# Order of three steps in the retention part: the first masked scores and the first forward state on VectorE, and half a value block and a transposed output on TensorE

## The chip, the cores and the metric

The kernel runs on the 8 cores of one Trainium2 chip, the same program on each with its own data. The metric is the device time of the slowest core. Before the change the median of three runs is 1190.71 us (1190.32 to 1191.01). Every core carries 1536 tokens (12 chunks of 128 rows): cores 0 to 3 one sample of 1024 latent tokens and two prompts, cores 4 to 7 six prompts.

## What is computed

One layer of a hybrid backbone: a SwiGLU feed-forward block, a mixer, a second SwiGLU block, each behind a modulated RMS norm. The mixer is what the change touches:

```
z = h @ w_in
q, k, v, g, u, vs, gates = split(z)
of, Sf = retention_chunkwise(q, k, v, log_g[0], S0f)
ob, Sb = retention_chunkwise(flip(q), flip(k), flip(v), log_g[1], S0b)
r = norm_per_head(of + flip(ob))
ret_out = (silu(g) * r * g_ret) @ w_ret_br
sp = w_sp applied to chunks of norm(gelu(vs)) + b_sp
sg_out = (gelu(u) * sp) @ w_sg_br
y = (sigmoid(gate_r) * ret_out + sigmoid(gate_s) * sg_out) @ w_out

# one step of the chunkwise retention
scores = einsum('bhid,bhjd->bhij', qc, kc) * dmask
o = einsum('bhij,bhje->bhie', scores, vc) + einsum('bhid,bhde->bhie', qc * q_dec, S)
S = S * chunk_dec + einsum('bhjd,bhje->bhde', kc * k_dec, vc)
```

The outputs are the layer's result for prompts and samples, and the final forward and backward states of the prompts.

## The kernel before, in words

Five engine programs are written by hand and share one list of steps, the function `order`. Each engine runs through the whole list and takes up the steps that it has a function for; between engines there are counting semaphores. So the order of instructions on an engine is the order of the steps in the list, and within a step the order in its function. Tokens go in two groups, G = 0 (chunks 0 to 7) and G = 1 (chunks 8 to 11).

After the keys, values and backward states of a group come the steps of the forward pass, a software pipeline over `i`. In one turn TensorE makes the query block of chunk i (`q`, 8 matmuls of 128x512), the output of chunk i-2 (`o`, 12 matmuls of 128x256: masked scores times values, decayed queries times the forward and the backward state), transposes keys and queries of chunk i-1 (`kq`), makes its state update (`uf`), transposes the gated output of chunk i-3 (`rgT`), makes the scores of chunk i-1 (`sc`) and the gate block (`g`). VectorE rotates the queries (`q`, `qa`; lines 1640, 1641, 1650, 1651), updates the forward state (`uf`, line 1674, four instructions), decays the queries (`qd`, line 1702), masks the scores (`sc`, line 1732, the tile that the code calls Pm), makes the statistics of the output (`o`, lines 1711 to 1722) and gates it (`rg`, line 1727). ScalarE copies the transposed keys and queries out (`kq`, line 1236), makes the scaled copy of the state that TensorE reads (`uf`, line 1247), normalizes the output (`norm`, line 1255) and copies the transposed output with its gain (`rgT`, line 1265). GpSimd decays the queries for the backward direction (line 1897), weighs the keys (line 1891) and makes the reciprocal root (lines 1875, 1878).

For chunk 0 the state update of VectorE needs the copy of ScalarE at line 1247 to be done, since both read the loaded start state.

When `i` has passed the last chunk, the pipeline drains: `o` of the last chunk, `rgT` of the last but one, the value blocks of the spatial branch (`vs`, 16 matmuls of 128x512 a chunk, in two halves, each half in its own bank of PSUM), `rgT` of the last. The value block's first half uses the weights in slots 5 and 6 (group 0) or 1 and 2 (group 1), the second half the next two. The first value block of a group goes to banks 4 and 5, where the output of the last but one chunk has stood until `norm` has read it; the transposed outputs go to bank 7.

Of the kernel before, what the change touches and what calls it, by code (L numbers as in the profile page):

```python
# [168 lines left out]
def order(on):  # L169
# [115 lines left out]
    for G in range(2):  # L285
        first, last = chunks(G)[0], chunks(G)[-1]
        blocks = [(e, t) for e in range(8) for t in tiles(G)]
        for i in range(first, last + 4):
# [10 lines left out]
                on("qd", G, i - 1)  # L299
            for j, t in FILL.get(i, ()) if G else ():  # L300
                on("hid", 2, j, t)
            if first <= i - 3:
                on("rgT", G, i - 3)
            if first <= i - 2 <= last:
# [110 lines left out]
def build_program():  # L415
# [20 lines left out]
    with es:  # L436
# [221 lines left out]
        banks = Ring(8)  # L658
# [4 lines left out]
        def pe_prog(pe):  # L663
# [32 lines left out]
            def toks2(group, wname, cidx, last, *frees, at=None):  # L696
                if at is None:
                    at = (banks.i + banks.i % 2) % 8
                    banks.i += banks.i % 2 + 2
                for half in range(2):  # L700
                    b, before = banks.give(at + half, 1, group, *frees)
                    toks(group, b, before, wname + (half,), cidx, last, half == 1)
                banks.place[group] = at
# [276 lines left out]
            def rgT(G, cidx):  # L980
# [5 lines left out]
                    ins = pe.transpose(out=out[:, e * 128:(e + 1) * 128], in_=rg[:, e * 128:(e + 1) * 128], identity=identB[:])  # L986
                ins.then_inc(*m.up("pe_sum", ("rgT_ps", cidx)))

            def vs(G, cidx):
                toks2(("vs_ps", cidx), ("vs", G), cidx, cidx == chunks(G)[-1], ("gvs", cidx), at=(4, 2, 0, 6)[cidx % 4])  # L990
                banks.i = 6 if cidx in (1, 9) else 0

            def u(G, e, t):
# [84 lines left out]
                        o_ = (kk % 2) * 1024 + half * 512  # L1078
                        mm(ps[:, b + half, :], ypre_[G][:, kk, tok(G, cidx)], w[:, o_:o_ + 512], kk == 0, kk == 7, *names)

            steps = {"tab": tab, "rs": rs, "col": col, "mt": mt, "ada": ada, "T": T, "hid": hid, "seven": seven, "last7": last7, "y": y, "yp": yp, "y3": y3, "K": K, "UB": UB, "q": q, "g": g, "kq": kq, "uf": uf, "sc": sc, "o": o, "rgT": rgT, "vs": vs, "u": u, "sp": sp, "ring": ring, "gates": gates, "gates7": gates7, "W": Wo}

            def on(name, *args):
                slots.stage += 1
# [234 lines left out]
        def dve_prog(v):  # L1319
# [359 lines left out]
                state("ub_ps", cidx, n, ct_b(cidx), 1, before_b(cidx), ("Sbbf", cidx), ("Sb", cidx), *S_free(n))  # L1679

            def uf(G, cidx):
                n = n_f(cidx)
                other = [("Sb", 0)] if n == 8 else []
                state("uf_ps", cidx, n, ct_f(cidx), 0, before_f(cidx), ("Sfbf", cidx), ("Sf", cidx), *S_free(n), *other)
# [44 lines left out]
            def sc(G, cidx):  # L1729
                for w in m.need("dve", ("sc_ps", cidx), ("MT",), *([("o_ps", cidx - 1)] if cidx else [])):  # L1730
                    v.wait_ge(*w)
                v.tensor_tensor(out=Pm, in0=ps[:, banks.at(("sc_ps", cidx)), :], in1=MT[:], op=ALU.mult).then_inc(*m.up("dve_tile", ("Pm", cidx)))

            def vs(G, cidx):
                i = cidx % 2
# [509 lines left out]
```

## Time and profile before

| what | value |
|---|---|
| median of three runs | 1190.71 us |
| profiled execution | 1189.14 us |
| its span on the slowest core (core 5) | 1187.3 us |
| spans of the eight cores | 1186.0 to 1187.3 us |
| TensorE (PE) busy | 1128.9 us, 95% |
| VectorE (DVE) busy | 717.2 us, 60% |
| ScalarE (ACT) busy | 480.2 us, 40% |
| GpSimd (POOL) busy | 319.2 us, 27% |
| PE share of the chain that ended last | 84% |
| DVE share of that chain | 5% |
| granted TensorE clock | 0.998 on every core |

The span runs from the first to the last instruction of a core, in the profiled execution; about 1.8 us of that execution's time lie outside it. An engine's busy share is an average over stages, so it doesn't say where TensorE waits. A record of a matmul lasts until its result is out, so records that follow each other without a wait overlap: 16 matmuls of 128x512 start 0.22 us apart though each lasts 0.38 us.

### The profile page before, as it was taken

How to read it: one execution, taken by the hardware profiler on the slowest of the kernel's cores; microseconds unless marked ns; L12 is line 12 of the kernel's file. 1: busy time of each engine (PE TensorE's matmuls, PEld its weight loads, DVE VectorE, ACT ScalarE, POOL GpSimd, SP SyncE). 2: the span in 40 equal slices, each digit the busy share in tenths (PEclk: the TensorE clock that was granted, in tenths of full speed). 3: DMA queues.
4: the chain of work that ended last, by engine and by line, in shares of the span. 5: the costliest groups of instructions: out<-in, count | busy, mean ns of one | idle time of the engine just before them, and what ended most of it. 6: DMA issues, size and time to landing. Idle time of an engine off the chain costs nothing.

```text
span 1187.3 us, 19657 instructions; the slowest of 8 cores (1186.0 to 1187.3 us)
## 1 busy us (share of the span) xinstructions
PE 1128.9 (95%) x6482; PEld 581.8 (49%) x6482; DVE 717.2 (60%) x1302; ACT 480.2 (40%) x890; POOL 319.2 (27%) x469
## 2 busy tenths in 40 slices
PE   1699999999999989999999999999999999999996
PEld 1344666654444545545444444554444466664443
DVE  0238777762343889858555477566334567776864
ACT  1444544441322537842233264473124245451222
POOL 3312344321113024422322252332112224330122
PEclk9999999999999999999999999999999999999999
DMA  9996866834339862338997469689997737333342
GB/s 174 211 196 113 144 96 107 154 72 116 107 107 183 210 138 65 71 73 134 183 172 116 82 211 193 120 139 161 169 187 169 126 70 126 55 69 91 107 142 88
DMA packets 44018, 155.73 MB, mean 131 GB/s; under 512 B 5624, under 2 KB 5904, under 8 KB 43920
## 3 DMA queue, kind: packets, MB, share of 16 engines
q0 software_dynamic: 27312, 97.66, 50.8%
q1 hardware_dynamic: 14880, 50.53, 13.9%
q10 hardware_dynamic: 1728, 6.29, 1.4%
q8 instruction: 54, 0.88, 0.3%
q14 instruction: 44, 0.36, 0.1%
HBM read 226.93 MB, written 25.19 MB: 212 GB/s over the span
## 4 chain that ended last, share of the span: by engine, by line
PE 84%; DVE 5%; DMA 4%; issue 3%; ACT 2%; POOL 1%; DVEq 0%; SPq 0%; ACTq 0%; POOLq 0%
PE ps L670 82%; DMA sb_W<-w_all 2%; DMA sb_U<-x_in 2%; PE ps L769 1%; DVE sb_Sa L1674 0%; ACT sb_U L1236 0%; ACT sb_xn L1255 0%; DVE sb_hT L1434 0%; PE ps L950 0%; ACT sb_junk L1163 0%; POOL sb_ssq L1863 0%; DVE sb_Sb L1674 0%; PE ps L986 0%; DVE sb_W L1481 0%; POOL sb_ssq L1860 0%
## 5 line engine op out<-in xcount | busy, mean ns | idle before, releaser
L670 PE MATMUL ps<-sb_hT,sb_W 128*128 128x512 bf16 (+1 forms) x1828 | 381.4, 360 | 3.9 <-DMA sb_W<-w_all 3.6
L670 PEld LDWEIGHTS ps<-sb_hT,sb_W 128*128 128x128 bf16 x1828 | 176.9, 98 | 175.8 <-issue 13.2
L670 PE MATMUL ps<-sb_W,sb_U 128*128 128x512 bf16 x918 | 203.0, 379 | 0.2 <-DVE sb_t L1443 0.2
L670 PE MATMUL ps<-sb_W,sb_hT 128*128 128x512 bf16 x768 | 171.1, 379 | 1.1 <-DVE sb_U L1457 0.8
L1852 POOL DMA_DIRECT2D sb_W<-w_all x186 | 103.5, 562 | 253.9 <-PE ps L670 240.0
L670 PEld LDWEIGHTS ps<-sb_W,sb_U 128*128 128x128 bf16 x918 | 89.3, 98 | 105.5 <-issue 0.4
L670 PE MATMUL ps<-sb_U,sb_W 128*128 128x512 bf16 (+1 forms) x532 | 116.3, 367 | 0.6 <-DVE sb_U L1769 0.6
L670 PEld LDWEIGHTS ps<-sb_W,sb_hT 128*128 128x128 bf16 x768 | 74.0, 98 | 86.3 <-issue 2.6
L1860 POOL TENSOR_SCALAR sb_ssq<-sb_ssq 128x1 f32<-128x1 f32 x72 | 23.3, 323 | 281.4 <-ACT sb_junk L1145 111.6
L1911 POOL TENSOR_TENSOR sb_W<-sb_W 128x512 bf16<-128x512 bf16 x30 | 41.3, 1375 | 162.7 <-DVE sb_xn L1594 81.9
L670 PEld LDWEIGHTS ps<-sb_U,sb_W 128*128 128x128 bf16 x532 | 52.0, 98 | 57.4 <-issue 1.1
L1193 ACT ACTIVATE sb_tmp<-ps 128x384 f32<-128x384 f32 x60 | 29.5, 491 | 107.7 <-PE ps L670 53.8
L1145 ACT ACTIVATE sb_junk<-ps 128x1024 bf16<-128x1024 f32 x26 | 26.6, 1024 | 111.3 <-PE ps L670 111.3
L1443 DVE SCALAR_TENSOR_TENSOR sb_t<-ps,sb_ssq,sb_RG 128x1024 f32<-128x1024 f32 x17 | 21.8, 1283 | 71.7 <-POOL sb_ssq L1863 71.7
L670 PE MATMUL ps<-sb_U 128*128 128x256 bf16 (+2 forms) x296 | 50.2, 284 | 6.8 <-ACT sb_U L1236 4.2
L1457 DVE TENSOR_TENSOR sb_U<-sb_tmp,ps 128x512 bf16<-128x512 f32 x42 | 28.6, 683 | 42.5 <-PE ps L670 32.8
L1612 DVE TENSOR_TENSOR sb_U<-sb_tmp,ps 128x384 bf16<-128x384 f32 x60 | 32.9, 549 | 30.6 <-PE ps L670 30.6
L1620 DVE TENSOR_TENSOR sb_tmp<-sb_tmp,ps 128x384 f32<-128x384 f32 x60 | 33.2, 554 | 27.2 <-PE ps L670 23.5
L1863 POOL TENSOR_TENSOR sb_ssq<-sb_ssq,sb_cols 128x1 f32<-128x1 f32 x72 | 46.7, 648 | 10.7 <-POOL sb_ssq L1860 0.2
L670 PE MATMUL ps<-sb_hT,sb_U 128*128 128x384 bf16 (+1 forms) x225 | 49.3, 351 | 0.0
L1180 ACT ACTIVATE sb_tmp<-ps 128x512 f32<-128x512 f32 x42 | 24.8, 596 | 56.9 <-PE ps L670 32.1
L1138 ACT ACTIVATE sb_hT<-ps 128x1024 bf16<-128x1024 bf16 x36 | 36.5, 1019 | 26.1 <-PE ps L769 26.1
(269 smaller groups left out, 1601.0 us busy)
## 6 DMA issues: line engine op xcount, KB each, us to landing
sb_W<-w_all POOLq DMA_DIRECT2D x186, 512.0 KB, 13.2
xs<-sb_xb SPq DMA_DIRECT2D x24, 512.0 KB, 3.7
sb_xb<-xs SPq DMA_DIRECT2D x24, 512.0 KB, 5.4
sb_U<-x_in SPq DMA_DIRECT2D x12, 512.0 KB, 17.6
sb_xb<-x_in SPq DMA_DIRECT2D x12, 512.0 KB, 5.5
y_out<-sb_xb SPq DMA_DIRECT2D x11, 512.0 KB, 3.3
st_out<-sb_Sb ACTq DMA_DIRECT2D x6, 512.0 KB, 9.8
st_out<-sb_Sa ACTq DMA_DIRECT2D x5, 512.0 KB, 8.4
```

Of the source, the lines that this page charges most:

```text
L670: ins = pe.matmul(out, lhsT=lhsT, rhs=rhs, start=start, stop=stop, skip_group_check=again)
L1138: a.activation(out=hT[:, :, cidx * 128:(cidx + 1) * 128], in_=src.rearrange("p (k q) -> p k q", q=128), func=AF.Copy).then_inc(*m.up("act_ ...
L1145: a.activation(out=two(junk[:]), in_=pair(b), func=AF.Square, scale=1.0 / 32, accum_out=ssq[:, n:n + 1]).then_inc(*m.up("act_tile", ("post ...
L1180: a.activation(out=tmp3[:, i, :], in_=ps[:, banks.at(("a_ps", L, j, t)), :], func=AF.Silu).then_inc(*m.up("act_tile", ("silu", L, j, t)))
L1193: a.activation(out=held7["r1"][n % 2], in_=x, func=AF.Copy).then_inc(*m.up("act_tile", ("r1", L, n)))
L1457: v.tensor_tensor(out=hidden[:, j, t * 512:(t + 1) * 512], in0=tmp3[:, i, :], in1=ps[:, banks.at(("b_ps", L, j, t)), :], op=ALU.mult).then ...
L1612: v.tensor_tensor(out=hidden[:, j, 768 * p:768 * p + 384], in0=held7["r1"][n % 2], in1=ps[:, banks.at(("X", L, n)), 0:384], op=ALU.mult).t ...
L1620: v.tensor_tensor(out=r1, in0=r1, in1=ps[:, banks.at(("Z", L, n)), 0:384], op=ALU.add).then_inc(*m.up("dve_tile", ("c11", L, n)))
L1852: g.dma_start(out=Wt[i % NSLOT][:], in_=w_all[WIDX[key]]).then_inc(*m.up(f"w{i % NSLOT}", ("w", name), step=16))
L1860: g.tensor_scalar(out=col, in0=ssq[:, n:n + 1], scalar1=EPS, scalar2=more, op0=ALU.add, op1=ALU.add).then_inc(*m.up("pool_tile", ("eps", n)))
L1863: g.tensor_tensor(out=col, in0=col, in1=half[:, 0:1], op=ALU.pow).then_inc(*m.up("pool_tile", done))
L1911: g.tensor_tensor(out=A21, in0=A11, in1=A21, op=ALU.subtract).then_inc(*m.up("pool_tile", ("ssum", L, j, 2)))
```

## The change

In the list of steps a new step `vshalf` stands in the drain of both groups, in the turn `last + 2`, ahead of `rgT` of the last but one chunk. TensorE alone has a function for it: the first half of the first value block. The step `vs` of that chunk then makes the second half only, where it stood. On VectorE the state update of chunk 0 moves out of step `uf` to the end of step `sc`; all other chunks keep their order. No instruction is added or removed.

```diff
@@ order
+            if i == last + 2:
+                on("vshalf", G, first, 0)
             if first <= i - 3:
                 on("rgT", G, i - 3)
@@ pe_prog
+            def vshalf(G, cidx, half):
+                b, before = banks.give(4 + half, 1, ("vs_ps", cidx), ("gvs", cidx))
+                toks(("vs_ps", cidx), b, before, ("vs", G, half), cidx, False, half == 1)
+                banks.place[("vs_ps", cidx)] = 4
+
             def vs(G, cidx):
-                toks2(("vs_ps", cidx), ("vs", G), cidx, cidx == chunks(G)[-1], ("gvs", cidx), at=(4, 2, 0, 6)[cidx % 4])
+                if cidx == chunks(G)[0]:
+                    vshalf(G, cidx, 1)
+                else:
+                    toks2(("vs_ps", cidx), ("vs", G), cidx, cidx == chunks(G)[-1], ("gvs", cidx), at=(4, 2, 0, 6)[cidx % 4])
@@ dve_prog
             def uf(G, cidx):
+                if cidx:
+                    forward(cidx)
+
+            def forward(cidx):
                 n = n_f(cidx)
@@ dve_prog, sc
                 v.tensor_tensor(out=Pm, in0=ps[:, banks.at(("sc_ps", cidx)), :], in1=MT[:], op=ALU.mult).then_inc(*m.up("dve_tile", ("Pm", cidx)))
+                if cidx == 0:
+                    forward(0)
```

VectorE at the head of the forward pass of group 0, before. `sb_t1` are the query halves of the rotation, `sb_qdec` the decay of the queries, `sb_MT` the mask, `sb_Sa<-sb_xb` the first forward state:

```order
L1640 TENSOR_TENSOR sb_t1<-ps,sb_tmp3 128x512
L1641 TENSOR_TENSOR sb_t1<-ps,sb_tmp3 128x512
L1674 SCALAR_TENSOR_TENSOR sb_Sa<-sb_xb,sb_cc,ps 128x256 x4
L1702 TENSOR_TENSOR sb_U<-sb_U,sb_qdec 128x512
L1732 TENSOR_TENSOR sb_U<-ps,sb_MT 128x512
L1650 TENSOR_TENSOR sb_U<-sb_t1 128x4x64
L1651 TENSOR_TENSOR sb_U<-sb_t1 128x4x64
```

The same place after (the line numbers are those of the changed kernel):

```order
L1650 TENSOR_TENSOR sb_t1<-ps,sb_tmp3 128x512
L1651 TENSOR_TENSOR sb_t1<-ps,sb_tmp3 128x512
L1716 TENSOR_TENSOR sb_U<-sb_U,sb_qdec 128x512
L1746 TENSOR_TENSOR sb_U<-ps,sb_MT 128x512
L1684 SCALAR_TENSOR_TENSOR sb_Sa<-sb_xb,sb_cc,ps 128x256 x4
L1660 TENSOR_TENSOR sb_U<-sb_t1 128x4x64
L1661 TENSOR_TENSOR sb_U<-sb_t1 128x4x64
```

The decayed queries and the masked scores now stand ahead of the four state instructions; the last two rows, the rotated queries of chunk 1, keep their place behind all of them.

TensorE in the drain of group 0, before. The first two rows end the output of chunk 7; `sb_identB` marks transposes, here the gated output of chunk 6; `sb_W5` to `sb_W8` are the weights of the value block:

```order
L670 MATMUL ps<-sb_Sfbf,sb_U 128x256
L670 MATMUL ps<-sb_U 128x256
L986 MATMUL ps<-sb_identB,sb_U 128x128 x8
L670 MATMUL ps<-sb_W5,sb_hT 128x512 x4
L670 MATMUL ps<-sb_W6,sb_hT 128x512 x4
L670 MATMUL ps<-sb_W7,sb_hT 128x512 x4
L670 MATMUL ps<-sb_W8,sb_hT 128x512 x4
```

The same place after:

```order
L672 MATMUL ps<-sb_Sfbf,sb_U 128x256
L672 MATMUL ps<-sb_U 128x256
L672 MATMUL ps<-sb_W5,sb_hT 128x512 x4
L672 MATMUL ps<-sb_W6,sb_hT 128x512 x4
L988 MATMUL ps<-sb_identB,sb_U 128x128 x8
L672 MATMUL ps<-sb_W7,sb_hT 128x512 x4
L672 MATMUL ps<-sb_W8,sb_hT 128x512 x4
```

Eight matmuls of the value block have gone ahead of the eight transposes. The drain of group 1 changes in the same way, with slots 1 to 4.

## Rows read from the trace of the kernel before

**Rows 1.** Waits of TensorE from 500 us on: us in total, times, longest.
```profile
PE ps L986 <- DVE sb_U L1727: 1.5, 2, 0.9
```

**Rows 2.** Timeline, first forward chunk: start us, us, engine, line, operation, count, [idle before].
```profile
438.12 1.15 POOL L1897 TENSOR_TENSOR sb_U<-sb_U,sb_qdec 128x512 bf16<-128x512 bf16 x1 [2.72 <-ACT sb_U L1236]
438.12 0.38 PE L670 MATMUL ps<-sb_U 128*128 128x128 bf16 x4 [0.83 <-ACT sb_U L1236]
438.72 1.89 PE L670 MATMUL ps<-sb_W,sb_hT 128*128 128x512 bf16 x8 [0.22 <-DVE sb_t L1641]
439.23 1.04 POOL L1891 TENSOR_TENSOR sb_U<-sb_U,sb_kd 128x512 bf16<-128x512 bf16 x1
439.29 1.65 DVE L1674 SCALAR_TENSOR_TENSOR sb_Sa<-sb_xb,sb_cc,ps 128x256 f32<-128x256 f32 x4 [0.71 <-ACT sb_Sfbf L1247]
440.86 0.42 DVE L1702 TENSOR_TENSOR sb_U<-sb_U,sb_qdec 128x512 bf16<-128x512 bf16 x1
441.19 0.68 DVE L1732 TENSOR_TENSOR sb_U<-ps,sb_MT 128x512 bf16<-128x512 f32 x1
...
442.02 0.27 PE L670 MATMUL ps<-sb_U 128*128 128x256 bf16 x1 [1.41 <-DVE sb_U L1732]
...
442.13 0.42 DVE L1651 TENSOR_TENSOR sb_U<-sb_t 128x256 bf16<-128x256 f32 x1
...
443.36 0.61 PE L950 MATMUL ps<-sb_identB,sb_U 128*128 128x128 bf16 x8
```

**Rows 3.** Timeline, two places where VectorE and GpSimd read SBUF together.
```profile
431.16 1.04 POOL L1891 TENSOR_TENSOR sb_U<-sb_U,sb_kd 128x512 bf16<-128x512 bf16 x1 [5.93 <-PE ps L670]
431.46 1.01 DVE L1650 TENSOR_TENSOR sb_U<-sb_t 128x256 bf16<-128x256 f32 x1
...
578.99 1.39 POOL L1934 TENSOR_TENSOR sb_W<-sb_W 128x512 bf16<-128x512 bf16 x1 [12.06 <-DVE sb_U L1787]
...
580.07 0.86 DVE L1824 TENSOR_TENSOR sb_U<-sb_tmp 128x512 bf16<-128x512 f32 x1
580.35 1.59 POOL L1937 TENSOR_TENSOR sb_U<-sb_W,sb_U 128x512 bf16<-128x512 bf16 x1
```

**Rows 4.** Timeline, a later chunk, its output on TensorE last, and one row of the drain.
```profile
488.56 1.15 POOL L1897 TENSOR_TENSOR sb_U<-sb_U,sb_qdec 128x512 bf16<-128x512 bf16 x1 [2.01 <-ACT sb_U L1236]
488.72 3.62 PE L670 MATMUL ps<-sb_W,sb_hT 128*128 128x512 bf16 x16
489.24 0.49 DVE L1721 TENSOR_SCALAR sb_rn<-sb_mv 128x4 f32<-128x4 f32 x1
...
491.62 0.68 DVE L1732 TENSOR_TENSOR sb_U<-ps,sb_MT 128x512 bf16<-128x512 f32 x1
...
492.45 0.27 PE L670 MATMUL ps<-sb_U 128*128 128x256 bf16 x1
...
503.89 0.17 DVE L1721 TENSOR_SCALAR sb_rn<-sb_mv 128x4 f32<-128x4 f32 x1
```

**Rows 5.** Timeline, drain of group 0.
```profile
498.71 1.93 ACT L1255 ACTIVATE sb_xn<-ps,sb_rn 128x256 f32<-128x256 f32 x4
...
500.82 0.27 PE L670 MATMUL ps<-sb_Sfbf,sb_U 128*128 128x256 bf16 x1
...
500.93 0.27 PE L670 MATMUL ps<-sb_U 128*128 128x256 bf16 x1
...
502.11 0.61 PE L986 MATMUL ps<-sb_identB,sb_U 128*128 128x128 bf16 x8 [0.91 <-DVE sb_U L1727]
```

**Rows 6.** Timeline, drain of group 1.
```profile
786.96 0.27 PE L670 MATMUL ps<-sb_U 128*128 128x256 bf16 x1
...
787.81 0.61 PE L986 MATMUL ps<-sb_identB,sb_U 128*128 128x128 bf16 x8 [0.58 <-DVE sb_U L1727]
...
788.51 2.17 ACT L1265 ACTIVATE sb_U<-ps,sb_cols 128x128 bf16<-128x128 bf16 x8 [1.26 <-PE ps L986]
...
791.50 1.02 ACT L1255 ACTIVATE sb_xn<-ps,sb_rn 128x256 f32<-128x256 f32 x2 [0.82 <-POOL sb_rn L1878]
```

More of the change, by code:

```diff
@@ L1079, in Wo @@
                         mm(ps[:, b + half, :], ypre_[G][:, kk, tok(G, cidx)], w[:, o_:o_ + 512], kk == 0, kk == 7, *names)
-            steps = {"tab": tab, "rs": rs, "col": col, "mt": mt, "ada": ada, "T": T, "hid": hid, "seven": seven, "last7": last7, "y": y, "yp": yp, "y3": y3, "K": K, "UB": UB, "q": q, "g": g, "kq": kq, "uf": uf, "sc": sc, "o": o, "rgT": rgT, "vs": vs, "u": u, "sp": sp, "ring": ring, "gates": gates, "gates7": gates7, "W": Wo}
+            steps = {"tab": tab, "rs": rs, "col": col, "mt": mt, "ada": ada, "T": T, "hid": hid, "seven": seven, "last7": last7, "y": y, "yp": yp, "y3": y3, "K": K, "UB": UB, "q": q, "g": g, "kq": kq, "uf": uf, "sc": sc, "o": o, "rgT": rgT, "vs": vs, "vshalf": vshalf, "u": u, "sp": sp, "ring": ring, "gates": gates, "gates7": gates7, "W": Wo}
             def on(name, *args):
```

## The prediction

> **What bounds the kernel.** Read first the busy shares and the chain that ended last, in the table of the profile: TensorE is busy 95% of the span and holds 84% of the chain, at full granted clock. Next the waits of TensorE alone, then the timeline at those that the change touches. There are three. At the first forward chunk TensorE stands 1.41 us until the masked scores are there [rows 2]; in the two drains it stands 0.9 and 0.58 us until VectorE has gated the output that is to be transposed [rows 1, 5, 6]. A microsecond taken from TensorE's queue at these places is one of the whole time if no other engine is late next. From 500 us on its other waits are on VectorE, ScalarE or both, for work that TensorE itself released shortly before, and none is on a load, so what is gained should move along to the end.
>
> One correction to the waits. Matmul records overlap: 16 of 128x512 take 3.62 us and 8 take 1.89 [rows 2, 4], so 8 more cost 1.73 us, 0.216 each; the outputs' matmuls start 0.11 apart [rows 5]. A stall costs the time from when the next matmul could have started, not from when the last one's record ended. By this the three stalls are larger. First chunk: the 8 matmuls at 438.72 let the next start at 438.72 + 1.73 = 440.45, and it starts at 442.02: 1.57 us. Drain 0: 500.93 + 0.11 = 501.04 to 502.11: 1.07. Drain 1: 786.96 + 0.11 = 787.07 to 787.81: 0.74.
>
> **First chunk.** The moved work is six VectorE instructions in another order; nothing else moves with them, no DMA, and no wait is new. Before, VectorE is free at 439.29 - 0.71 = 438.58 and waits for ScalarE's copy of the start state; then four state instructions (start to next start 440.86 - 439.29 = 1.57), the decayed queries (441.19 - 440.86 = 0.33), the mask, done at 441.87; TensorE starts the output 0.15 later, so 0.15 is the price of a signal [rows 2]. After, the decayed queries can be taken up at 438.58. But at 438.12 to 439.27 GpSimd works on its own decayed queries, two inputs out of SBUF as well, and here the two engines exclude each other. The row that shows it: a VectorE sum that takes 0.41 elsewhere begins at 431.46, lasts 1.01 and ends at 432.47, 0.27 behind the end of GpSimd's instruction at 432.20 [rows 3]. I apply that: the decayed queries end at 439.27 + 0.27 = 439.54. The mask starts 0.09 before its predecessor's end (441.19 against 440.86 + 0.42 = 441.28), so at 439.45, and ends at 440.13; the scores' own matmuls are done at 438.50 [rows 2]. TensorE could start the output at 440.28, and gets to it at 440.45. The stall of 1.57 is gone whole, at this point.
>
> What is late next is the rotation of the queries of chunk 1, which stands behind the state now as before. From the mask's start to the start of its last instruction it was 442.13 - 441.19 = 0.94 [rows 2]; now the state's 1.57 come between: 439.45 + 0.94 + 1.57 = 441.96, done at 442.38, and TensorE can transpose these queries at 442.53. Before, it started the transposes at 443.36, the four of the keys first; four of 128x128 take 0.38 and eight take 0.61 [rows 2], so four more cost 0.23 and the queries' part began at 443.59. The gain that remains is 443.59 - 442.53 = **1.06 us**, and TensorE waits about half a microsecond at the queries. Everything behind (ScalarE's copy, the scores of chunk 1) starts from there.
>
> Bounds. Above: without the exclusion the mask starts at 438.91, the rotation is done at 441.84 and TensorE doesn't wait for it: 1.57. Below: if GpSimd's next instruction (at 439.23, to 440.27) also goes ahead of the waiting VectorE, everything is 1.00 later, the queries' part comes at 443.53, and the gain is 0.06. The second place of rows 3 speaks for VectorE having its turn between two: its product waits from 580.07, ends at 580.93, and GpSimd's instruction, in its queue from 580.35, needs 1.59 us, ending 1.01 behind it. So I take the middle, 1.06.
>
> The Trainium skill states the rule as a lock ("SBUF — State Buffer", section "Who interferes with whom"): VectorE with two inputs in SBUF and a GpSimd instruction that reads SBUF share one read port, and whoever comes first holds it for its whole instruction. By it the gain is 1.06, without it 1.57; the trace agrees, with the 1.01 us of rows 3.
>
> Does it last through the chunks? VectorE is here only 442.55 - 442.38 = 0.17 ahead of before, TensorE 1.06, so VectorE has lost 0.89 against it. Chunks 6 and 7 have no room for that: the output of chunk 6 starts at 492.45, 0.15 behind its mask's end at 492.30, though the 16 matmuls before would have let it start at 488.72 + 16 x 0.216 = 492.18 [rows 4]. What makes up for it is the same exclusion: the small instruction of line 1721 lasts 0.49 and ends at 489.73, with GpSimd's at 489.71, where it takes 0.17 beside an idle GpSimd [rows 4]. GpSimd's instruction follows TensorE's transposes, so it comes 1.06 sooner, and VectorE gets back up to 0.32 a chunk until it is in step again, after three of the five chunks between. I count no loss.
>
> **Drains.** Eight matmuls of the value block, 1.73 us, fill the stall and the same eight are missing behind; no instruction and no load is added. Their weights have been there since well before the pass. They need bank 4, free when ScalarE has normalized the output of the last but one chunk: 498.71 + 1.93 + 0.15 = 500.79 against 501.04 [rows 5]. The transposes then start at 501.04 + 1.73 = 502.77, behind the gated output, which made them start at 502.11: no stall. Gain **1.07**. In drain 1 they start at 787.07 + 1.73 = 788.80, 0.99 later than now, and the gain is **0.74**. The wait that could be new is ScalarE's: its eight copies of line 1265 follow the transposes by 0.70, so 789.50 to 791.67, and line 1255 behind them began at 791.50 after an idle 0.82 [rows 6]. It starts some 0.09 later. Behind it hang the last gated output, a table load and the first activations of value blocks, but TensorE reaches the last transposes 9 us behind the first, and the later value blocks are waited for by ScalarE, not the other way round. In drain 0 the delay is 0.66, under an equal room. I count nothing. If the records are taken at their face (0.91 and 0.58), the two drains give 1.49 in place of 1.81.
>
> **Sum.** 1.06 + 1.07 + 0.74 = 2.87 us of the profiled execution's 1189.14: 1186.27. That execution lies 1.57 under the median of 1190.71; the same step from the median gives 1187.84, so **1187.9**. Bounds of the sum: 0.06 + 1.49 = 1.55 (1189.2) and 1.57 + 1.81 = 3.38 (1187.3).
>
> **Rivals.**
> - *The lag stays (13%).* If VectorE doesn't get its 0.89 back before chunk 6, TensorE waits there, and of the first term 0.17 remain: 0.17 + 1.81 = 1.98, so 1188.7. For it: no room in chunks 6 and 7. Against: the 0.32 of line 1721. GpSimd going first (0.06 + 1.81, 1188.8) shows nearly the same time and is counted in.
> - *No exclusion (8%).* 3.38, 1187.3. Against it stand both places of rows 3.
> - *Given back later (14%).* Somewhere behind, TensorE waits for something that doesn't follow from its own work (a load in a crowded stretch, or ScalarE's tail of a drain); half or more of 2.87 is lost: about 1189.6. For it: loads fill the DMA engines right behind the first drain. Against it: these loads are released by TensorE's own progress, and no wait on one is recorded there.
> - *Slower (3%).* TensorE's head start brings GpSimd's decayed queries (1.15) onto VectorE's gating of line 1727, which has two inputs in SBUF, in every chunk from 1 to 6. If each of the six chunks loses half of the 1.15, that is 3.5 against the gain of 2.87: about 1191.3. It decides from the point where GpSimd starts before the gating has ended. Now it starts 0.7 ahead of line 1721 [rows 4], which stands behind the gating and the eight instructions of the statistics, and I move it by 0.9 at most.
> - *My forecast:* 62%.
>
> **How the numbers follow.** About 0.2% (2.4 us, so below 1188.3) is what a measurement of this kernel can tell from no change. The forecast is only 0.5 us beyond it. Of my 62%, some 49 fall beyond when half a microsecond of scatter between sets of runs is allowed; with the 8 of no exclusion and 1 of the others, 58% faster, 39% the same, 3% slower. The range from 1186.7 to 1189.6 takes in both bounds of the sum and the middle of "given back".
>
> **What would show it.** In the changed trace: no wait before the first output; decayed queries of about 0.96 us (438.58 to 439.54) ahead of the mask; a wait of TensorE of about half a microsecond inside the transposes behind the first output; line 1721's counterpart shorter in chunks 1 to 3 and back to about 0.49 later; the drains' transposes with no idle before them, between 8 and 24 value matmuls; the counterpart of line 1255 in drain 1 with no idle ahead. The forecast is wrong if the first chunk gives under 0.6, if a wait for masked scores grows in chunks 6 or 7, or if TensorE's sum of waits behind 530 us rises.

## The result: about 3 us faster, and the profile after

| | before | after |
|---|---|---|
| median of all 13 runs each | 1191.01 us | 1188.06 us |
| ratio | | 0.9975, 95% interval 0.9967 to 0.9984 |
| profiled execution | 1189.14 us | 1187.87 us, span 1186.0 |

The kernel is faster by more than can be confused with no change; 1187.9 had been forecast. Runs that were disturbed (one die at a lower clock; here one of 13 before and three of 13 after, all at 1325 us or more) are left out of the ratios, here and below.

The two profiled executions are only 1.27 us apart. The changed one had a worse start: its scores of chunk 0 begin at 439.66 us, 1.54 later than before [rows 2], because of waits for weights ahead of the change (28.9 us in all up to there, before 26.6). So nothing below is read from absolute times. I measure on TensorE, from one instruction of it to a later one (S0 to S7: the scores of chunks 0 to 7 of group 0, the `128x128 bf16 x4` row of the matmul line):

| stretch on TensorE, us | before | after | gain |
|---|---|---|---|
| S0 to S1 | 7.17 | 6.12 | 1.05 |
| S1 to S2 | 8.59 | 8.70 | -0.11 |
| S2 to S3 | 8.86 | 8.88 | -0.02 |
| S3 to S7 | 33.01 | 33.01 | 0 |
| S7 to the first `u` matmul, behind the first two value blocks of group 0 | 13.71 | 12.65 | 1.06 |
| last output of group 1 to its last transposes | 9.93 | 9.19 | 0.74 |
| sum | | | 2.72 |

Where a text below says "first value block" as the end of a stretch, it means this same `u` matmul (`ps<-sb_hT,sb_W`, 509.46 us before and 509.02 after).

Two rows of the page of the kernel after, TensorE's busy time and the shares of the chain that ended last. The chain stands as before. The busy time of 1122.3 us against 1128.9 is no gain: 88 matmul records are missing on this core (6394 of 6482), as they are on cores 0 and 6 of the profile before, and the cores that have all of them show 1127.9 to 1129.1 us after. Line numbers are higher by 2 to 16 in the new text: 672 is 670, 988 is 986, 1265 is 1255, 1651 is 1641, 1684 is 1674, 1716 is 1702, 1735 is 1721, 1741 is 1727, 1746 is 1732.

```profile
PE 1122.3 (95%) x6394; PEld 581.4 (49%) x6482; DVE 717.6 (61%) x1302; ACT 479.2 (40%) x890; POOL 318.9 (27%) x469
...
PE 84%; DVE 5%; DMA 4%; issue 3%; ACT 2%; POOL 1%; DVEq 0%; ACTq 0%; SPq 0%; POOLq 0%
```

The waits of TensorE from 500 us on, kernel after (total, times, longest):

```profile
PE ps L672 <- DVE sb_Sfbf L1527: 1.1, 1, 1.1
PE ps L672 <- DVE sb_U L1467: 0.8, 1, 0.8
PE ps L672 <- issue: 0.7, 4, 0.2
PE ps L771 <- DVE sb_Sa L1684: 0.7, 1, 0.7
```

The entry that led this list, 1.5 us in two waits for line 1727 [rows 1], is gone. The waits for other engines are as before. The entry "issue" (0.7 us in four) is new on this core but not made by the change: it stands with the same numbers on cores 0 and 6 of the profile before, and both times only on cores that lack the 88 records. A gap where a record is missing looks like a wait.

The first forward chunk, timeline of the kernel after, engine by engine (start, us, engine, line; idle before it in brackets). It answers to [rows 2]:

```profile
439.66 0.38 PE L672 MATMUL ps<-sb_U 128*128 128x128 bf16 x4 [0.83 <-ACT sb_U L1246]
440.26 1.89 PE L672 MATMUL ps<-sb_W,sb_hT 128*128 128x512 bf16 x8 [0.22 <-DVE sb_t L1651]
441.99 0.27 PE L672 MATMUL ps<-sb_U 128*128 128x256 bf16 x1
...
443.30 0.39 PE L952 MATMUL ps<-sb_identB,sb_U 128*128 128x128 bf16 x4
444.08 0.38 PE L952 MATMUL ps<-sb_identB,sb_U 128*128 128x128 bf16 x4 [0.39 <-DVE sb_U L1661]
...
440.03 1.06 DVE L1716 TENSOR_TENSOR sb_U<-sb_U,sb_qdec 128x512 bf16<-128x512 bf16 x1
441.02 0.68 DVE L1746 TENSOR_TENSOR sb_U<-ps,sb_MT 128x512 bf16<-128x512 f32 x1
441.62 1.64 DVE L1684 SCALAR_TENSOR_TENSOR sb_Sa<-sb_xb,sb_cc,ps 128x256 f32<-128x256 f32 x4
...
443.52 0.41 DVE L1661 TENSOR_TENSOR sb_U<-sb_t 128x256 bf16<-128x256 f32 x1
...
439.66 1.16 POOL L1913 TENSOR_TENSOR sb_U<-sb_U,sb_qdec 128x512 bf16<-128x512 bf16 x1 [2.72 <-ACT sb_U L1246]
440.77 1.22 POOL L1907 TENSOR_TENSOR sb_U<-sb_U,sb_kd 128x512 bf16<-128x512 bf16 x1
```

What to see: the output starts at 441.99, straight behind the eight matmuls (440.26 + 8 x 0.216 = 441.99). VectorE's decayed queries begin while GpSimd's are under way, last 1.06 us and end at 441.09, 0.27 behind GpSimd's end at 440.82; then mask, state, rotation. The transposes wait in their middle, 0.39 by the records and 444.08 - (443.30 + 0.23) = 0.55 by starts, for the rotated queries. That is the wait that took the place of 1.57 us.

The drains, kernel after, answering to [rows 5] and [rows 6]:

```profile
501.66 1.89 PE L672 MATMUL ps<-sb_W,sb_hT 128*128 128x512 bf16 x8
503.39 0.61 PE L988 MATMUL ps<-sb_identB,sb_U 128*128 128x128 bf16 x8
...
504.10 2.17 ACT L1275 ACTIVATE sb_U<-ps,sb_cols 128x128 bf16<-128x128 bf16 x8 [1.93 <-PE ps L988]
506.42 0.56 ACT L1265 ACTIVATE sb_xn<-ps,sb_rn 128x256 f32<-128x256 f32 x1 [0.16 <-POOL sb_rn L1894]
...
788.35 0.61 PE L988 MATMUL ps<-sb_identB,sb_U 128*128 128x128 bf16 x8
...
789.05 2.17 ACT L1275 ACTIVATE sb_U<-ps,sb_cols 128x128 bf16<-128x128 bf16 x8 [2.25 <-PE ps L988]
791.06 0.62 ACT L1265 ACTIVATE sb_xn<-ps,sb_rn 128x256 f32<-128x256 f32 x1
```

Neither row of transposes has an idle in brackets. ScalarE's copies follow each by 0.70, as before, and what stands behind them is not late by anything that counts: the normalization of drain 1 starts 4.55 us behind the start of the last output matmul (786.51), before it was 4.54 [rows 6].

The small loss, chunk 1 to 2. First the kernel after, GpSimd, VectorE, ScalarE and TensorE, then the same places before:

```profile
448.96 1.04 POOL L1907 TENSOR_TENSOR sb_U<-sb_U,sb_kd 128x512 bf16<-128x512 bf16 x1
...
449.03 1.26 DVE L1716 TENSOR_TENSOR sb_U<-sb_U,sb_qdec 128x512 bf16<-128x512 bf16 x1
...
449.11 1.93 ACT L1265 ACTIVATE sb_xn<-ps,sb_rn 128x256 f32<-128x256 f32 x4 [2.44 <-POOL sb_rn L1894]
...
451.29 0.27 PE L672 MATMUL ps<-sb_U 128*128 128x256 bf16 x1
...
454.03 0.61 PE L988 MATMUL ps<-sb_identB,sb_U 128*128 128x128 bf16 x8 [0.39 <-DVE sb_t L1651]
```

```profile
448.08 1.31 POOL L1891 TENSOR_TENSOR sb_U<-sb_U,sb_kd 128x512 bf16<-128x512 bf16 x1
...
448.08 0.41 DVE L1702 TENSOR_TENSOR sb_U<-sb_U,sb_qdec 128x512 bf16<-128x512 bf16 x1
...
448.22 1.93 ACT L1255 ACTIVATE sb_xn<-ps,sb_rn 128x256 f32<-128x256 f32 x4 [2.04 <-POOL sb_rn L1878]
...
450.69 0.27 PE L670 MATMUL ps<-sb_U 128*128 128x256 bf16 x1
```

Two things differ. VectorE's decayed queries of chunk 1 last 1.26 in place of 0.41: GpSimd's key product had started 0.07 us ahead of them. The rotation sum two instructions behind them, which GpSimd's product had held up before, gives back 0.24 of that (0.65 before, 0.41 after). And the output of chunk 1 starts 451.29 - 445.78 = 5.51 us behind S1, before 450.69 - 445.29 = 5.40. The experiments say whether the first is the cause of the second.

### The profile page after: what moved, and what is told of

Same layout as the page of the kernel before. It is cut to its first block, busy times and chain, and to the rows that moved or that the text cites. A ratio compares the mean times of both kernels' runs of the same rounds, so it can differ in the third digit from the quotient of the medians.

```text
span 1186.0 us, 19567 instructions; the slowest of 8 cores (1184.6 to 1186.0 us)
## 1 busy us (share of the span) xinstructions
PE 1122.3 (95%) x6394; PEld 581.4 (49%) x6482; DVE 717.6 (61%) x1302; ACT 479.2 (40%) x890; POOL 318.9 (27%) x469
## 4 chain that ended last, share of the span: by engine, by line
PE 84%; DVE 5%; DMA 4%; issue 3%; ACT 2%; POOL 1%; DVEq 0%; ACTq 0%; SPq 0%; POOLq 0%
PE ps L672 82%; DMA sb_W<-w_all 2%; DMA sb_U<-x_in 2%; PE ps L771 1%; DVE sb_hT L1444 1%; ACT sb_U L1246 1%; DVE sb_Sa L1684 1%; PE ps L952 0%; DVE sb_t L1782 0%; ACT sb_junk L1173 0%; POOL sb_ssq L1879 0%; ACT sb_U L1241 0%; DVE sb_W L1491 0%; POOL sb_ssq L1876 0%; PE ps L988 0%
## 5 line engine op out<-in xcount | busy, mean ns | idle before, releaser
L672 PE MATMUL ps<-sb_hT,sb_W 128*128 128x512 bf16 (+1 forms) x1798 | 376.6, 359 | 7.9 <-DMA sb_W<-w_all 5.4
L672 PE MATMUL ps<-sb_W,sb_hT 128*128 128x512 bf16 x747 | 168.6, 379 | 2.2 <-DVE sb_U L1467 0.8
L1155 ACT ACTIVATE sb_junk<-ps 128x1024 bf16<-128x1024 f32 x26 | 26.6, 1023 | 111.3 <-PE ps L672 111.3
```

Source lines behind the costliest of these rows:

```text
L672: ins = pe.matmul(out, lhsT=lhsT, rhs=rhs, start=start, stop=stop, skip_group_check=again)
L1155: a.activation(out=two(junk[:]), in_=pair(b), func=AF.Square, scale=1.0 / 32, accum_out=ssq[:, n:n + 1]).then_inc(*m.up("act_tile", ("post ...
```

## The experiments

All are edits of the kernel after. S0 to S1, S1 to S3 and S0 to S7 are stretches of group 0 as above; "drain 0" and "drain 1" are the last two rows of that table. The first two rows here are for reference. Statistics first, mask first + keys late and the two kernels of the last section ran on another chip, where the kernel before takes 1189.53 us and not 1190.7 to 1190.8; ratios are always to the kernel before on the same chip. In the two kernels with the gate half, eight matmuls (1.73 us) stand ahead of the scores that otherwise stand behind them, so their S7 is a later point of the work: they are compared by the whole stretch from S0 to the first `u` matmul, given in their section.

| kernel | ratio to before [95%] | S0-S1 | S1-S3 | S0-S7 | drain 0 | drain 1 |
|---|---|---|---|---|---|---|
| before | 1 | 7.17 | 17.45 | 57.63 | 13.71 | 9.93 |
| after | 0.9975 [0.9967, 0.9984] | 6.12 | 17.58 | 56.71 | 12.65 | 9.19 |
| scores only | 0.9990 [0.9979, 1.0000] | 6.12 | 17.57 | 56.70 | 13.70 | 9.93 |
| drains only | 0.9984 [0.9975, 0.9993] | 7.17 | 17.45 | 57.62 | 12.65 | 9.19 |
| mask first | 0.9969 [0.9957, 0.9981] | 5.60 | 17.58 | 56.18 | 12.64 | 9.19 |
| rotation first | 0.9979 [0.9970, 0.9988] | 5.57 | 18.17 | 56.75 | 12.64 | 9.19 |
| keys late | 0.9973 [0.9963, 0.9983] | 6.12 | 17.58 | 56.71 | 12.64 | 9.19 |
| full block | 0.9988 [0.9978, 0.9998] | 6.12 | 17.57 | 56.70 | 12.64 | 9.81 |
| gate half | 0.9971 [0.9960, 0.9982] | 6.28 | 18.28 | 57.16 | 11.40 | 9.19 |
| gate half + keys late | 0.9960 [0.9945, 0.9975] | 6.28 | 17.75 | 56.68 | 11.27 | 9.19 |
| statistics first | 0.9978 [0.9968, 0.9988] | 6.12 | 17.46 | 56.59 | 12.64 | 9.18 |
| mask first + keys late | 0.9970 [0.9958, 0.9982] | 5.60 | 17.58 | 56.18 | 12.65 | 9.19 |

### Scores only, drains only: is the gain the sum of its parts?

Scores only: the half value block is not taken ahead. Drains only: the state of chunk 0 stays ahead of the mask.

```
-            if i == last + 2:
-                on("vshalf", G, first, 0)
...
             def vs(G, cidx):
-                if cidx == chunks(G)[0]:
-                    vshalf(G, cidx, 1)
-                else:
+                if True:
```
```
             def uf(G, cidx):
-                if cidx:
-                    forward(cidx)
+                forward(cidx)
...
-                if cidx == 0:
-                    forward(0)
```

> Only the VectorE part of the change: decayed queries and mask of chunk 0 ahead of the first forward state; both drains as before. Yardsticks on TensorE's timeline, before and changed kernel: scores of chunk 0 to scores of chunk 1 7.17 and 6.12 us; scores of chunk 0 to scores of chunk 7 57.63 and 56.71; scores of chunk 7 to the first u matmul (drain 0) 13.71 and 12.65; last output to last transposes (drain 1) 9.93 and 9.19. Theory (the three parts add up, each where it stands): 6.12, 56.71, 13.71, 9.93, and 0.9 to 1.05 us less in all, ratio 0.9992. Rival (the head start of the first chunk is absorbed before the end, and what the changed kernel gained came from the drains): ratio 1.000 although the first yardstick shows 6.12.

> Only the two drains are changed; VectorE's order at the first chunk is as before. Theory by start intervals: yardsticks 7.17, 57.63, 12.64 and 9.19, and 1.07 + 0.74 = 1.81 us less in all, ratio 0.9985. Rival, by the recorded idle times: 0.91 + 0.58 = 1.49, yardsticks 12.80 and 9.35, ratio 0.9987. Rival, ScalarE's tail eats drain 1: 9.19 there, but the idle of TensorE behind it grows by as much, and 1.07 in all.

Measured: 1189.9 and 1188.93 us beside 1190.82 of before on the same chip (medians of all runs). The yardsticks add to a hundredth: the first part is 1.05 less 0.12 (57.63 - 56.70 = 0.93), the second 1.06 + 0.74. The times alone say less: the interval of scores only reaches 1.0000. The drains are worth what starts say and not what records say: 9.93 - 9.19 = 0.74, where the record of the wait had 0.58 [rows 6]. And the loss of 0.13 behind S1 belongs to VectorE's order alone: S1 to S3 is 17.57 with it and 17.45 without.

### Mask first: is the 1.06 made of GpSimd's turn at SBUF?

```
             def qd(G, cidx):
+                if cidx:
+                    decay(cidx)
+
+            def decay(cidx):
...
                 if cidx == 0:
+                    decay(0)
                     forward(0)
```

> The changed kernel, and for chunk 0 VectorE masks the scores first, then decays the queries, then updates the state. Theory (VectorE's decayed queries wait behind GpSimd's product because both read two operands from SBUF; the mask reads PSUM and doesn't wait): the mask starts at the end of the query rotation's products (within 0.1 us), the decayed queries last about 0.41 in place of 1.06, the state starts about 0.5 earlier, TensorE's wait at the queries of chunk 1 (0.39) goes; first yardstick 5.6 in place of 6.12, 0.3 to 0.5 us less in all than the changed kernel, ratio to before 0.9972. Rival (the 1.06 us belong to the instruction or to its wait for ScalarE, not to GpSimd): the decayed queries last 1.06 here too, the state starts no earlier, the first yardstick stays at 6.1 and the ratio at 0.9975.

Timeline of this kernel, VectorE's mask and decayed queries and GpSimd's key product:

```profile
441.19 0.69 DVE L1750 TENSOR_TENSOR sb_U<-ps,sb_MT 128x512 bf16<-128x512 f32 x1
441.80 0.42 DVE L1720 TENSOR_TENSOR sb_U<-sb_U,sb_qdec 128x512 bf16<-128x512 bf16 x1
441.81 1.30 POOL L1912 TENSOR_TENSOR sb_U<-sb_U,sb_kd 128x512 bf16<-128x512 bf16 x1
```

The mask reads PSUM and runs beside GpSimd; the decayed queries start 0.6 behind the mask, are first this time, by 0.01 (0.42), and GpSimd's product lasts 1.30. S0 to S1 falls by 0.52 to 5.60, as expected: the 0.55 for which TensorE still waited at the queries is all but gone, and the bound of 1.57 for a first chunk without GpSimd's turn is reached (7.17 - 5.60).

### Rotation first: would the rotated queries do better ahead of the state?

The state of chunk 0 moves behind the rotation of chunk 1's queries.

```
                     rope_add(qrot_(cidx), cidx, ("q_read", cidx), ("qrot", cidx), ...)
+                if cidx == 1:
+                    forward(0)
...
-                if cidx == 0:
-                    forward(0)
```

> The changed kernel, and VectorE rotates the queries of chunk 1 ahead of the first forward state, so that the state is the last of the four. Theory: the rotation's first sum meets GpSimd's key product (its next instruction) and waits for its end, lasting about 0.8 in place of 0.41; TensorE has no wait at the queries of chunk 1, but the state now ends about 0.5 us behind the point where TensorE wants its bank for the state update of chunk 1: first yardstick 6.0 to 6.2, no better than the changed kernel, ratio 0.9975. Rival (only the order behind the mask matters, GpSimd doesn't): the rotation is done early, the state ends 0.2 behind, first yardstick 5.8, ratio 0.9973.

Timeline of TensorE in this kernel:

```profile
444.67 0.60 PE L672 MATMUL ps<-sb_U 128*128 128x256 bf16 x4 [0.42 <-DVE sb_Sa L1684]
...
445.57 0.38 PE L672 MATMUL ps<-sb_U 128*128 128x128 bf16 x4 [0.31 <-ACT sb_U L1246]
...
451.69 0.27 PE L672 MATMUL ps<-sb_U 128*128 128x256 bf16 x1 [0.56 <-ACT sb_xn L1265]
```

A miss in the small, right in the sum. TensorE does wait 0.42 for the state, but this wait lies inside the one for ScalarE's copy, which shrinks from 0.88 to 0.31; so S0 to S1 is 5.57. It is lost one chunk later: S1 to S2 is 9.30 in place of 8.70, where the output of chunk 1 waits 0.56 for ScalarE's line 1265. This is the first sight of the wait that turns out to be the cause of most of the 0.13.

### Keys late: is the 0.13 the collision of the decayed queries?

GpSimd's key product of chunks 3 to 7 waits until VectorE has gated an earlier output. (The rows and stretches of this run are those of core 5.)

```
                 frees = [("ub_ps", cidx)] if cidx - 2 < chunks(G)[0] else [("uf_ps", cidx - 2)]
+                if G == 0 and cidx > 2:
+                    frees.append(("rg", cidx - 3))
```

> The changed kernel, and in group 0 GpSimd's weighted keys of a chunk wait until VectorE has gated the output three chunks before, so that they no longer start together with VectorE's decayed queries. Aimed at the part that the forecast missed: in the changed kernel the decayed queries of chunks 1 and 2 last 1.26 and 1.17 us in place of 0.41, and TensorE waits 0.39 and 0.33 for VectorE's query rotation ahead of the transposed outputs. Theory (those waits are the collisions handed on): 0.41 in both chunks, the two waits shrink to 0.2 or less each, scores of chunk 1 to scores of chunk 3 17.45 as before in place of 17.58, 0.1 to 0.2 us less in all, ratio 0.9974. Rival (VectorE's lag is its own work, the collision is hidden in it): 0.41 each, but waits of 0.39 and 0.33 and 17.58 stay.

```profile
447.94 0.42 DVE L1716 TENSOR_TENSOR sb_U<-sb_U,sb_qdec 128x512 bf16<-128x512 bf16 x1
...
453.39 0.38 PE L672 MATMUL ps<-sb_U 128*128 128x128 bf16 x4 [0.16 <-ACT sb_U L1246]
```

Neither forecast came whole: the collision is gone (0.42), and with it the wait of 0.39 ahead of the transposed output, but S1 to S3 does not move: 17.58. TensorE waits 0.16 for ScalarE's copy instead. So the 0.85 us by which GpSimd's product lengthens the decayed queries cost this kernel nothing.

### Statistics first: what the 0.13 is

Go back to the two traces of chunk 1 at the end of the section on the result. In the kernel after, ScalarE's line 1265 ends at 451.04 (449.11 + 1.93) and TensorE's output of chunk 1 starts 0.25 later, at 451.29; it needs the banks that ScalarE has just read. In rotation first, where this wait is recorded, it is 0.26 (449.50 + 1.93 = 451.43 to 451.69). Before the change ScalarE ended at 450.15, the same 0.25 would have made it 450.40, and TensorE came at 450.69: a room of 0.29. From S0 to ScalarE's start it is 9.45 us, before 10.10: ScalarE has come forward by 0.65, TensorE by 1.05. The difference of 0.40 less the room of 0.29 is 0.11, and 8.70 - 8.59 is 0.11. To test it, VectorE takes the statistics of chunk 0's output ahead of the rotation products of chunk 2:

```
-            def q(G, cidx):
+            def q(G, cidx, late=False):
                 src = ps[:, banks.at(("q_ps", cidx)), :]
+                if G == 0 and cidx == 2 and not late:
+                    return
...
                 v.tensor_scalar(out=rn[:, i, 4:8], in0=mvv[:, :, 0], ...)
+                if G == 0 and (cidx + 2) == 2:
+                    q(G, cidx + 2, True)
```

> The kernel after with one swap on VectorE: the statistics of chunk 0's output (batch statistics, aggregates, mean and variance, 1.42 + 0.38 + 0.25 us) stand ahead of the products of chunk 2's query rotation, not behind them. Theory A (the 0.11 us that the kernel after loses between the scores of chunks 1 and 2 is a wait for a bank: the output of chunk 1 needs the banks from which ScalarE normalizes chunk 0's output, ScalarE is done at 451.04 and TensorE starts at 451.29, where the block ahead was done at 451.18): ScalarE gets its factors about 1.2 us earlier, scores of chunk 1 to scores of chunk 2 go back from 8.70 to 8.59 us, and the decayed queries of chunk 1 last 0.42 in place of 1.26, since GpSimd's key product has passed by then. Theory B (the loss comes from the collision with GpSimd or from something else on VectorE): 8.70 stays although ScalarE is early. By A the time is 0.1 below the kernel after, ratio 0.9974; the yardstick decides, not the time.

```profile
447.36 1.04 POOL L1911 TENSOR_TENSOR sb_U<-sb_U,sb_kd 128x512 bf16<-128x512 bf16 x1
...
448.56 0.41 DVE L1718 TENSOR_TENSOR sb_U<-sb_U,sb_qdec 128x512 bf16<-128x512 bf16 x1
...
447.50 1.93 ACT L1265 ACTIVATE sb_xn<-ps,sb_rn 128x256 f32<-128x256 f32 x4 [2.04 <-POOL sb_rn L1898]
...
449.97 0.27 PE L672 MATMUL ps<-sb_U 128*128 128x256 bf16 x1
```

The output starts 449.97 - 444.57 = 5.40 behind S1, as before, and S1 to S2 is 8.59, as before. ScalarE had been done at 449.43. This kernel is also without the collision (0.41), but keys late had taken that away alone and gained nothing, and in the kernel after the mask ends at 450.89, early enough for TensorE, whose block ahead lets it start at 451.18. So of the 0.13, 0.11 are this wait. The remaining 0.02 between S2 and S3 I leave. The time (0.9978, same as the kernel after within its interval) can't tell 0.1 us.

### Full block: how much may go ahead of the transposes?

```
                 on("vshalf", G, first, 0)
+                on("vshalf", G, first, 1)
```

The step `vs` then makes nothing for this chunk.

> The changed kernel with the whole first value block (16 matmuls, 3.46 us) ahead of the last but one transposed output in both drains, in place of half of it. Theory (behind the transposes hangs ScalarE's tail: eight copies, normalization of the last output, gating, last transposes; half a block just fits into it): ScalarE's copies start 1.73 later, the last gated output about 1.6 later, TensorE waits about 0.7 and 0.6 us at the last transposes; scores of chunk 7 to the first u matmul stay 12.65, last output to last transposes 9.8 in place of 9.19; 1.3 us more in all than the changed kernel, ratio 0.9986. Rival (the tail has room, any filler will do): no wait, ratio 0.9975.

```profile
798.05 0.61 PE L989 MATMUL ps<-sb_identB,sb_U 128*128 128x128 bf16 x8 [0.46 <-DVE sb_U L1742]
```

The first transposes are covered here too, but ScalarE and VectorE get their work 1.73 us later, and now the last transposes wait; of drain 1's 0.74 there remain 0.12 (9.93 - 9.81). In drain 0 too the last transposes wait (0.46, at 512.56 us), but behind the point to which the yardstick runs; the ratio of 0.9988 shows that cost. Of the two amounts tried, half a block is the better one.

### Gate half, keys late, and the control: what bounds the chunks now?

In most chunks TensorE stands 0.38 for ScalarE's copy of the transposed keys and queries. Gate half puts half of the gate block of the same chunk into that gap, with the mask first; the other half stays where the block stood:

```
+            if G == 0 and 1 <= i - 1 <= last:
+                on("ghalf", G, i - 1, 0)
             if first <= i - 1 <= last:
                 on("sc", G, i - 1)
```

> The kernel with the mask first at chunk 0, and in group 0 the first half of the gate block (8 matmuls) ahead of the scores of the same chunk, to fill the 0.38 us that TensorE waits there in every chunk for ScalarE's copy (0.88 at chunk 1). Theory (with GpSimd's keys where they are, VectorE stays behind once TensorE runs ahead, and its decayed queries meet GpSimd in every chunk, so VectorE keeps a period near 8.6 us and TensorE waits for masks instead): the waits at the scores go, waits of 0.3 or so for masks or query rotations come, at most 0.5 us less in all than the mask-first kernel (0.9969). Rival (TensorE alone sets the period): 0.38 less per chunk, 2.5 us less in all, ratio 0.9948.

> The kernel before this one and GpSimd's weighted keys late, as in the first of this job. Theory: without the collisions the period of VectorE, GpSimd and ScalarE together is about 8.27 us (8.59 less 0.32), so six chunks give 0.3 each: 1.5 to 2.2 us less in all than the mask-first kernel, ratio about 0.9954. Rival (collisions don't set the period): the same as the kernel before this one.

> Control for the kernel that takes half a gate block ahead of the scores and delays GpSimd's keys: mask of chunk 0 ahead of the decayed queries, GpSimd's key products late, no gate half. Theory A (late keys alone gain nothing, since ScalarE's copy is the next limit; the gain of that kernel is the half block that TensorE works on while ScalarE copies): first scores to scores of chunk 1 5.60, then 17.58 to chunk 3, as with the mask first alone; ratio 0.997. Theory B (late keys make the gain): first scores to first value block 68.0 in place of 68.8, ratio 0.996.

TensorE's waits from 436 to 510 us, kernel with the gate half, without late keys:

```profile
PE ps L998 <- DVE sb_t L1661: 1.4, 4, 0.4
PE ps L674 <- DVE sb_U L1760: 1.1, 2, 0.6
PE ps L674 <- ACT sb_xn L1275: 1.0, 1, 1.0
```

and in the control, mask first and late keys without the gate half:

```profile
PE ps L672 <- ACT sb_U L1246: 4.0, 8, 0.9
```

With the gate half alone the waits for the copy turn into waits for the rotation products (1.4) and for masks (1.1): VectorE is late, since its decayed queries meet GpSimd's product in chunks 1, 2, 4 and 5 (1.16 to 1.28 in place of 0.41). Late keys take that away (0.41 or 0.42 in all eight chunks) and the 1.4 with it; the 1.1 for masks stays. Late keys without the gate half bring nothing: S0 to S7 is 56.18, with or without. So neither edit is worth much alone (S0 to the first `u` matmul: mask first 68.82, keys late on top 68.83, gate half 68.56), and the pair is worth 0.87 (67.95). That is about half of the 1.5 to 2.2 expected of it. By the yardstick it is the fastest kernel here, 1.41 us below the kernel after (69.36 - 67.95). Its ratio rests on three runs (median 1185.86), and the intervals of gate half and of the pair overlap, so the time alone does not separate them.

### Statistics first, put on top

Both are the pair above with the swap of the statistics, in chunk 0 only, and in every chunk of group 0 (condition `2 <= cidx <= 7`).

> Three edits on the kernel after (mask first, half a gate block ahead of the scores, keys late) and the swap of the statistics on VectorE for chunk 0. Theory A (the 0.99 us for which the output of chunk 1 waits there is the normalization of chunk 0's output, held up by VectorE's statistics): the wait is gone or below 0.1, scores of chunk 1 to chunk 2 9.42 -> 8.4 to 8.6, first scores to first value block 67.95 -> 67.0 to 67.3, ratio about 0.995. Theory B (another limit stands right behind, ScalarE's copy or the rotation of chunk 2's queries): below 0.3 us of it arrives.

> As the one before, with the swap in every chunk of the first group, chunks 2 to 7 of the queries. From chunk 1 on the output's last head is written about 0.4 us behind the time at which VectorE is free for its statistics, so VectorE stands idle there where the products would have filled it. Theory A (VectorE's order has slack in the later chunks): as the one before, within 0.3 us, and waits for masks (0.61 and 0.45) shrink. Theory B (VectorE is the next bound): up to 0.4 us per chunk is lost, first scores to first value block 1 to 2 us longer than in the one before.

In chunk 0 only: 1185.51 beside 1189.53, ratio 0.9966 [0.9953, 0.9978], no better than the pair; S0 to S7 is 56.82 against 56.68, and S0 to the first `u` matmul 68.08 against 67.95. The 0.99 for ScalarE is gone, and these came instead:

```profile
449.14 0.27 PE L674 MATMUL ps<-sb_U 128*128 128x256 bf16 x1 [0.61 <-DVE sb_U L1764]
...
452.14 0.61 PE L998 MATMUL ps<-sb_identB,sb_U 128*128 128x128 bf16 x8 [0.65 <-DVE sb_t L1661]
```

Theory B held: VectorE's mask and products stand right behind.

In every chunk: the one run that counts took 1209.14 us, 20 more than before, and S0 to the first `u` matmul is 91.47 in place of 68.08. Neither theory had this. Its waits of TensorE from 436 to 530 us:

```profile
PE ps L998 <- DVE sb_t L1661: 17.6, 5, 3.8
```

Its timeline, VectorE and TensorE in one chunk:

```profile
464.42 1.42 DVE L1741 BATCH_NORM_STATS2 sb_bn<-ps 128x6 f32<-128x256 f32 x4 [2.27 <-PE ps L674]
...
468.95 1.01 PE L998 MATMUL ps<-sb_identB,sb_U 128*128 128x128 bf16 x8 [3.75 <-DVE sb_t L1661]
```

TensorE in one stretch of it (length, busy time with instructions, granted clock, DMA share, GB/s):

```profile
480.00:500.00 20.00, 13.95 (x80) 0.83 0.03 11
```

I had looked only for idle time of VectorE. The transposed output is written to bank 7, in which the next chunk's queries lie until their products have read them. With the products behind the statistics, which need the output of the chunk before, TensorE's queue stands at the transposes until VectorE has done both, 3.5 to 3.8 us in each of five chunks. These waits are 17.6 of the 23.4 us; how much of the rest is the lower clock was not measured apart. In the turn of the single swap no transposed output goes to that bank yet, so this wait can't arise there, and the swap cost 0.13.

## Why the prediction was right, and where a step missed

1. **The stall of the first chunk, 1.57 us: right.** The output starts with no wait. The ends that I gave come out once moved by the 1.54 us of the start: decayed queries to 441.09 (439.54 + 1.54 = 441.08), mask to 441.70 (441.67), rotation done 443.93 (443.92), queries' transposes at 444.08 (444.07). Only the decayed queries' start was off: they begin 0.09 sooner than I had them and so last 1.06 in place of 0.96, with the same end. S0 to S1 gives 1.05 for 1.06.
2. **VectorE's turn between two instructions of GpSimd: right, and it decided the term.** The lower bound (GpSimd's next goes first, 0.06) did not come; mask first showed the upper one, 1.57, when the turn isn't needed. The Trainium skill ("SBUF — State Buffer", section "Who interferes with whom") has it as an exclusive lock on the ports that the two engines share; the 1.06 us of the decayed queries behind GpSimd's start and the 0.42 ahead of it (mask first) agree with it.
3. **"I count no loss" from VectorE's lag: the step that missed.** 0.13 us were lost in chunks 1 and 2. I had the lag right (0.89), and line 1735 is shorter as I said: 0.17, 0.17 and 0.25 in the first three chunks against 0.68, 0.51 and 0.76, and as before from then on (0.49). But I looked for its price at the masks of chunks 6 and 7 alone. Two things happened ahead of them. First, VectorE's decayed queries, 0.41 or 0.42 in every chunk of before, met GpSimd's product in chunks 1 and 2 (1.26 and 1.17): not foreseen, and free for TensorE, as keys late showed. But it changes how the lag went. The two collisions cost 0.85 + 0.76, less 0.24 and 0.25 that the rotation sums behind them gave back: 1.12. Line 1735 gave back 1.36, so the two together return 0.24 of the 0.89 and not all of it, as my sum had it. The rest came from the idle time of VectorE ahead of the gating, 0.25 and 0.28 before and none after in these chunks, and from the 0.13 that TensorE itself lost: 1.36 - 1.12 + 0.53 + 0.13 = 0.90. Second, the statistics of chunk 0, late with VectorE, held up ScalarE and so the banks for the output of chunk 1: 0.11, as statistics first showed. A lag on an engine has to be followed through everyone who gets something from it, up to the next place where a bank comes free.
4. **Drains, 1.07 and 0.74: right**, 1.06 and 0.74, by starts and not by records. I had freed bank 4 with 0.15 us behind ScalarE's end; by the 0.25 seen above it is 500.89, still ahead of 501.04. In drain 1 ScalarE's normalization is 0.01 late, not 0.09.
5. **Sum: 2.72 for 2.87**; what is short is the 0.13 of step 3 and two hundredths elsewhere. The medians give 2.95, in which 0.15 can't be seen.
6. **The rivals.** The lag that stays would have left S3 to S7 or the masks of chunks 6 and 7 longer; they are 33.01 as before. No exclusion: the decayed queries' 1.06 us, and the 0.52 that mask first gained, speak against it. Given back later: no wait of TensorE for another engine behind 500 us has grown, and from S0 to the end of TensorE's last matmul it is 737.31 us in place of 740.11, 2.80 less (over the eight cores 737.23 to 737.33, before 739.92 to 740.25). Slower: line 1741 keeps its length (1.21 to 1.23 in group 0, before 1.23), so GpSimd did not reach it.

## What to carry to other kernels

Count a stall from when the next instruction of its kind could have started, not from the end of a record; three estimates of this case came out within 0.01 us by that. When work is moved ahead on one engine, write down for each product of that engine how much sooner it now comes, and set it beside how much sooner its reader comes; the smallest room decides, and it may be a bank two engines away. When a wait is filled and another takes its place at once, two edits that are worthless alone can pay as a pair, so test them together too.

## What the runs showed of the hardware that I had not expected

- **Hundredths of a microsecond decide who holds SBUF.** Before, VectorE's decayed queries are 0.41 long although they start with GpSimd's key product (448.08 both) or 0.03 and 0.04 behind it (456.67 and 456.64; 465.53 and 465.49), and GpSimd takes 1.31 to 1.34. Starting 0.06 behind it (449.42 and 449.36, rotation first) or 0.07 (kernel after) they take 1.26, and GpSimd its 1.04. The stretch from the first start to the second end is nearly the same (1.31 us before, 448.08 to 449.39; 1.33 after, 448.96 to 450.29), but the loss is not: GpSimd's product is 0.27 to 0.30 longer when VectorE is first, VectorE's 0.85 longer when GpSimd is. Which of the two it is turns on a few hundredths of the recorded starts, and no source line sets these.
- **Long waits came with a lower clock.** In the last kernel the granted clock is 0.83 between 480 and 500 us, after waits of 3.5 to 3.8 us in several chunks; seven matmuls of 128x512 right behind one of the waits (496.32) take 3.19 us, near twice the 1.67 of the upper of the two levels (2.4 GHz), so they ran at the lower one (1.2 GHz); sixteen at 486.24 take 3.62, as at full clock. With the swap in chunk 0 only, where no wait in these chunks is over 0.83, the same stretch has 1.00.
- **Left open:** S2 to S3 is 8.86 us in the kernel before and 8.88 after, where its neighbours are 8.59; the other kernels that keep the gate block whole show 8.86 to 8.89. The change did not make it. In the kernel before it lies in the wait for ScalarE's copy ahead of S3, 0.66 in place of 0.38: the copy starts 0.98 behind the start of its transposes, a chunk earlier 0.71. What holds it was not sought.
